# Order of the heads of x beside the context's layers: later transposes, and pairs taken step by step together

### What is the reference?

```python
def mixer_ab(h_x, h_c, w_in, w_out, lam, sub_g, rpb, lam_init, cos, sin, with_ctx_out):
    ...
    k_all = jnp.concatenate([ak_ch, ak_xh], axis=1)
    v_all = jnp.concatenate([av_ch, heads(av_x, DIFF_HEADS)], axis=1)
    a_x = block_sweep(lambda qb, start: diff_attend(qb, k_all, v_all, lam_val), aq_xh)
    a_x = diff_out(a_x, sub_g, lam_init)

    b_x = neighbourhood_attention(bq_x, bk_x, bv_x, bk_c, bv_c, rpb)
    out_x = jnp.concatenate([a_x, b_x], axis=-1) @ w_out
    ...
def second_block(...):
    ...
        if ctx_out:
            ctx = ctx + mod_c[2] * o_c
            h_c = modulate(rmsnorm(ctx, norm_g[layer, 1]), mod_c[3], mod_c[4])
            ctx = ctx + mod_c[5] * swiglu_2(h_c, ffn_w1[layer], ffn_w3[layer], ffn_w2[layer])
```

### What does the change do?

For heads of kind `diff` and `near` of part 1 (the heads of `x`; `roomy` in the code), the steps of both members are put side by side: both scores, both exponentials, both scalings. The waits by the planner's clock become 0.8 us between the two scores and between the two scalings, 1.2 us between the exponentials; 2.5 instead of 2.0 us after the last exponential, and 3.5 instead of 1.5 us ahead of the transposes. The single heads (one member) get the 2.5 and the 3.5 us alone. All other heads keep their order and waits.

```diff
--- before.py
+++ after.py
@@ -457,7 +457,7 @@
     def head(self, name, nk, qbs=2, members=1, bias=False, sub=False, **spec):
 
         self.heads[name] = dict(nk=nk, qbs=qbs, members=members, bias=bias, sub=sub, **spec)
-        u = 0.43 * nk / 256
+        u, roomy = 0.43 * nk / 256, spec["kind"] in ("diff", "near") and spec["part"]
 
         def chain():
             if spec["kind"] == "near" and bias:
@@ -469,26 +469,30 @@
                 t.end = ("s", name, 1, 0)
                 self.put("loads", ("bias", hd))
             self.pt.take(("pt", name), self.ptc, True)
+            together = range(members) if roomy else None
             for qb in range(qbs):
-                for m in range(members):
-                    self.bank(("s", name, qb, m), self.bgc, True)
-                    self.put("s", name, qb, m, cost=2 * u if spec["kind"] == "mem" else u + 0.43 * bias)
-                    if qb == qbs - 1 and m == members - 1:
-                        self.scored.add(name)
-                    yield 1.5
-                    if m == 0:
-                        self.pp.take(("pp", name, qb), self.ppc, True)
-                    else:
-                        self.tmp.take(("tmp", name, qb, m), self.tmpc, True)
-                    self.small[name, qb, m] = 4 * (self.n["small"] % 32)
-                    self.n["small"] += 1
-                    self.put("e", name, qb, m)
-                    self.banks.let(("s", name, qb, m))
-                    yield 2.0
-                    self.put("n", name, qb, m)
-                    if m:
-                        self.tmp.let(("tmp", name, qb, m))
-                    yield 1.5
+                for some in [together] if roomy else [[m] for m in range(members)]:
+                    for m in some:
+                        self.bank(("s", name, qb, m), self.bgc, True)
+                        self.put("s", name, qb, m, cost=2 * u if spec["kind"] == "mem" else u + 0.43 * bias)
+                        if qb == qbs - 1 and m == members - 1:
+                            self.scored.add(name)
+                        yield 0.8 if roomy and m < members - 1 else 1.5
+                    for m in some:
+                        if m == 0:
+                            self.pp.take(("pp", name, qb), self.ppc, True)
+                        else:
+                            self.tmp.take(("tmp", name, qb, m), self.tmpc, True)
+                        self.small[name, qb, m] = 4 * (self.n["small"] % 32)
+                        self.n["small"] += 1
+                        self.put("e", name, qb, m)
+                        self.banks.let(("s", name, qb, m))
+                        yield 1.2 if roomy and m < members - 1 else 2.5 if roomy else 2.0
+                    for m in some:
+                        self.put("n", name, qb, m)
+                        if m:
+                            self.tmp.let(("tmp", name, qb, m))
+                        yield 0.8 if roomy and m < members - 1 else 3.5 if roomy else 1.5
                 self.bank(("t", name, qb), self.bgc)
                 self.put("t", name, qb, cost=u)
                 self.pp.let(("pp", name, qb))
```

### Where does the old version spend its time?

The page is one execution under the profiler, slowest core; times in us unless marked ns, Lnnn a source line. Parts: engine busy times, 40 slices in busy tenths (PEclk is TensorE's granted clock), DMA queues, the critical chain, the costliest instruction groups (busy, mean ns, idle before and its releaser), DMA issues.

```text
span 3752.3 us, 56647 instructions
## 1 busy us (share of the span) xinstructions
PE 3393.5 (90%) x24449; PEld 3109.0 (83%) x24449; DVE 2407.9 (64%) x3048; ACT 1875.9 (50%) x2195; POOL 0.2 (0%) x4
## 2 busy tenths in 40 slices
PE   7978979989689789999999999798678989999798
PEld 6968979989689679999999999676467789985598
DVE  6756745567567468888888888633565455555455
ACT  5453434445544257777777777322355444334343
POOL 0000000000000000000000000000000000000000
PEclk9989989999899789999999999898789899999899
DMA  6423455444234489899899898422322344531153
GB/s 242 160 89 119 150 202 181 173 158 152 94 109 169 167 322 355 332 349 350 335 353 350 330 357 337 166 79 101 135 84 87 132 153 155 179 118 37 45 190 114
DMA packets 102671, 723.49 MB, mean 193 GB/s; under 512 B 11664, under 2 KB 13328, under 8 KB 16528
## 3 DMA queue, kind: packets, MB, share of 16 engines
q1 hardware_dynamic: 102416, 719.80, 51.5%
HBM read 718.71 MB, written 1.05 MB: 192 GB/s over the span
## 4 chain that ended last, share of the span: by engine, by line
PE 77%; DVE 11%; ACT 7%; DMA 3%; issue 2%; SPq 0%; DVEq 0%; ACTq 0%
PE PS L1319 13%; PE PS L1321 13%; PE PS L1320 13%; PE PS L1272 6%; PE PS L1270 6%; PE PS L1271 6%; DVE WL L1995 3%; PE PS L1569 3%; ACT WH L1631 3%; PE PS L1567 3%; PE PS L1568 3%; PE PS L1386 2%; PE PS L1415 2%; PE PS L1349 1%; PE PS L1403 1%
## 5 line engine op out<-in xcount | busy, mean ns | idle before, releaser
L1995 DVE TENSOR_TENSOR WL<-RAW,WH 128x2048 fp32r<-128x2048 f32 (+2 forms) x425 | 958.7, 2257 | 640.6 <-ACT WH L1631 639.5
L1631 ACT ACTIVATE WH<-RAW 128x2048 fp32r<-128x2048 f32 (+2 forms) x425 | 799.3, 1882 | 286.4 <-PE PS L1321 185.7
L1319 PE MATMUL PS<-PH,WH 128*128 128x256 f32 x2464 | 719.1, 292 | 37.9 <-issue 8.6
L1320 PE MATMUL PS<-PL,WH 128*128 128x256 f32 x2464 | 704.1, 286 | 0.0
L1321 PE MATMUL PS<-PH,WL 128*128 128x256 f32 x2464 | 703.7, 286 | 0.0
L1995 DVE TENSOR_TENSOR WL<-F,WH 128x2048 fp32r<-128x2048 f32 x212 | 485.9, 2292 | 98.1 <-ACT WH L1631 97.3
L1319 PE MATMUL PS<-HPH,WH 128*128 128x256 f32 (+1 forms) x1648 | 501.3, 304 | 32.8 <-DVE HPL L2078 12.8
L1319 PEld LDWEIGHTS PS<-PH,WH 128*128 128x128 f32 x2464 | 479.1, 194 | 46.3 <-issue 26.4
L1320 PE MATMUL PS<-HPL,WH 128*128 128x256 f32 (+1 forms) x1648 | 484.1, 294 | 0.0
L1321 PE MATMUL PS<-HPH,WL 128*128 128x256 f32 (+1 forms) x1648 | 483.7, 294 | 0.0
L1320 PEld LDWEIGHTS PS<-PL,WH 128*128 128x128 f32 x2464 | 479.5, 195 | 1.4
(11 more groups left out here) (371 smaller groups left out, 5297.4 us busy)
## 6 DMA issues: line engine op xcount, KB each, us to landing
F<-in_moe_w SPq DMA_DIRECT2D x210, 1024.0 KB, 4.9
RAW<-in_ffn_w SPq DMA_DIRECT2D x130, 1024.0 KB, 4.8
RAW<-in_moe_w SPq DMA_DIRECT2D x126, 1024.0 KB, 5.1
RAW<-in_w_in SPq DMA_DIRECT2D x64, 1024.0 KB, 4.8
RAW<-in_ada_w SPq DMA_DIRECT2D x23, 1024.0 KB, 5.9
F<-in_ada_w SPq DMA_DIRECT2D x19, 1024.0 KB, 12.1
RAW<-in_w_kv SPq DMA_DIRECT2D x16, 1024.0 KB, 4.7
RAW<-in_w_in_ab SPq DMA_DIRECT2D x12, 1024.0 KB, 5.1
```

The source lines that it names most:

```text
L1319: T_.matmul(out, lh, rh, start=first, stop=False)
L1320: T_.matmul(out, lh, rl, start=False, stop=False)
L1631: S.activation(mem["WH"][:, t.s % NHL, 0:m], v.raws[t.slot][:, 0:m], ACT.Copy).then_inc(*ac.done("w_hi", t.s))
L1995: V.tensor_tensor(mem["WL"][:, t.s % NHL, 0:m], v.raws[t.slot][:, 0:m], mem["WH"][:, t.s % NHL, 0:m].bitcast(F32), sub).then_inc(*dv.done( ...
```

### How fast was the old version?

| | |
|---|---|
| median of 3 runs | 3756.11 us (3749.3 to 3759.41) |
| the profiled execution, its own time | 3754.05 us |
| its span in the profile | 3752.3 us |
| PE busy | 3393.5 us (90%) |
| DVE busy | 2407.9 us (64%) |
| ACT busy | 1875.9 us (50%) |
| mean granted TensorE clock | 0.941 |
| chain that ended last | PE 77%, DVE 11%, ACT 7%, DMA 3%, issue 2% |

### What was predicted before the run?

The prediction took TensorE's in-order stream to bound the re-ordered stage (274.5 us busy of 321.0). It summed 3756 - 18 (waits) - 3 (clock) + 5 (bank waits) = 3740 us, 8 times in 10 between 3718 and 3760 us.

### Did it help?

The edit hardly moved the run time (-0.42%).

The kernel with the change takes 3736.7 us (median of 20 runs, 3726.05 to 3755.25) against 3751.45 us before (20 runs, 3747.21 to 3759.41). The ratio is 0.9958, 95% interval 0.9948 to 0.9968, or 15.8 us of 3751.45.

A forecast was written before the change was run, and what follows sets the result against it.

The forecast's parts named there:

- That mechanism: Stage at 2683 to 3004 us: 18 of 38.4 us of TensorE idle ahead of the heads' transposes would go.
- the step: Between scaling and transpose: roughly one more part of a weight block, hiding 1.4 us or more; mean wait 3.2 us.
- The clock: TensorE in the stage: clock granted was 0.88; a denser stream may get some back, 3 us.
- New waits: Pairs of heads: two members hold two PSUM banks at once, which may cost 5 us in new waits for banks.
- The sum: Whole kernel: 3756 - 18 - 3 + 5 = 3740 us.
- Pairs and single heads: Waits ahead of transposes: 18.8 us in 5 for pairs until 2840 us, 19.5 us in 7 for single heads after.
- it removes no instruction: The re-ordered stage: the change adds and removes no instruction.
- The way to the other side: Single heads overrun the context's first two products: 15 us uncovered, 10 bank waits, 10 regained, 3771 us; slower by over 0.3%: 0.12.

### Why was the prediction right, and which of its terms were not?

**The cause of the gain.** TensorE waited less for VectorE at the heads' transposes, and its mean granted clock rose beside it. In the stage of the context's layers the idle time ahead of them fell from 38.9 to 16.6 us, and the stage from 373.7 to 353.6 us at equal work; over 20 runs each the kernel took 3736.7 us instead of 3751.45, a ratio of 0.9958 (0.9948 to 0.9968). The prediction had named these waits (38.4 us of them, in its slightly other window) as what the change would cut, and put 18 us on it; measured, 22.3 us. That mechanism was right, and its size a little small.

**How the waits come about: the step was half right.** The prediction counted how much of a weight block lies between scaling and transpose. It did say that the rest would return because VectorE and ScalarE are held up by weight splits; it did not see that this largely decides which transposes wait. Each weight tile (1 MB) is split by ScalarE into a high and by VectorE into a low part, in the fixed order of the planner's list. A scaling put soon after a weight tile is announced there stands, in VectorE's order, behind a split, and the split waits for ScalarE's half. In the trace of before a scaling ran 6 us after its exponential was done for that reason, and TensorE idled 4.7 us. Over the eight kernels traced, 81.6 of the 93.1 us of single-head waits stood behind such a scaling. With the order of before, and the single heads' scalings only held back until late in a tile, the idle ahead of the single heads' transposes fell from 20.1 to 3.5 us and the kernel was at least as fast as with the change itself (ratio 0.9931, 0.9913 to 0.9949), though the transposes stood hardly further behind the scalings (3.2 us by the planner's clock, 3.0 before). Distance helps as well: with the scalings put right behind a tile's announcement but the transposes 4.3 and 5.1 us behind them, 8.5 us of idle were left and the ratio was 0.9928 (0.9908 to 0.9947).

**The clock: too small.** The prediction put 3 us on TensorE's clock. Its busy time for the same 2,081 matmuls fell by 10.7 us, at a granted clock of 0.93 instead of 0.91. In the single heads' part, with equal matmuls, the clock was 0.93 with 20.1 us of these waits and 0.98 with 3.5, where the scalings were held back; the part was 28.3 us shorter for 16.6 us of waits less, 1.7 us for each.

**New waits: too small, and others than named.** The prediction put 5 us on waits for PSUM banks. The waits other than at the transposes rose by 13.2 us, from 10.7 to 23.9. Waits for a bank hardly moved: the one behind the copy of a modulation row (`MROW`) went from 4.4 to 3.2 us, and two small ones came in, 0.4 us behind another copy of the modulation (`MOD`) and 0.7 us of a transpose behind a norm (`R`). What grew is a pair's norm waiting for ScalarE's square (5.8 us, not there before), the context's norm sums (4.1 to 6.8), a low part of the hidden layer (0.7 to 4.3) and the transposed probabilities (1.5 to 3.4). The pairs' two banks at once cost nothing that shows.

**The sum.** 18 + 3 - 5 came to 16 us and 15.8 us were measured, but the terms are 22.3 + 10.7 - 13.2, which give 19.8 of the stage's 20.1 us in the profiled executions. Three terms too small cancelled; the nearness of the total is partly luck. The 4.3 us between the stage's 20.1 and the kernel's 15.8 are not accounted for; single executions of one kernel differ by more than that.

**Pairs and single heads: the halves do not add up.** The prediction treated both kinds alike. With the change made for the single heads alone the kernel was 23 us faster (ratio 0.9938, 0.9916 to 0.9959). Made for the pairs alone it brought nothing that can be measured (0.9994, 0.9981 to 1.0006): the pairs' waits fell from 18.8 to 4.3 us, but shorter pairs let the single heads start at another place in the tiles, where they waited 24.5 us instead of 20.1 at a clock of 0.92, and the waits other than at transposes rose from 10.7 to 20.6 us. So these 14.5 us less at the pairs brought no gain by themselves. Conversely, taking the members together with the last waits as they were, which leaves the single heads' steps alone, cut the single heads' waits from 20.1 to 1.6 us and gave 22 us (0.9941, 0.9925 to 0.9957). The longer waits alone gave 21 us (0.9943, 0.9924 to 0.9961). So where an edit of this kind happens to put the later heads can outweigh what it does to the heads that it was meant for.

**Fewer table loads are not the cause.** ScalarE's table loads in the stage fell from 38 to 28 with the change, where the prediction had said that it removes no instruction. But the pairs' change alone has 22 and no gain, and the single heads' alone has 36 and gains 23 us.

**The way to the other side** was an overrun of the single heads past the context's first two products, with bank waits on top. It did not come: the last product of a head's probabilities with its values starts at 2997.2 us, and 58.8 us of the stage follow it (53.2 before).

**What stays open.** The single heads' part alone has a lower ratio than the whole change, as have the longer waits alone and the members together alone, but all three intervals overlap that of the whole. Of the six orders only the one with the scalings right behind the announcement lies just below it (0.9908 to 0.9947 against 0.9948 to 0.9968), from another set of runs. Whether it truly beats the change, and if so why by more than its 3 us fewer single-head waits, is not settled. How the pairs would do with their scalings held back like this was not tried, and whether it was distance that cut the pairs' own waits was not tested apart. Nor was a run made that holds the clock and takes only the idle time away, so the split of the gain between the two rests on traces.

### What carries over to other kernels?

When background work is woven into a dense stream on in-order engines, place a step by the large in-order jobs around it (here the weight splits of 2.3 us on VectorE and 1.9 us on ScalarE), not only by its distance to the step before it. Measure each part of such a re-ordering with the rest in place, since a part that shortens its own waits can move later work onto worse places. And expect idle time on TensorE to cost more than its length: here 16 to 17 us of it less went with 27 to 28 us of time, 1.7 us for each.

### What did the runs show of the hardware?

Waits of at most 5.6 us each on TensorE, scattered over the 205 to 243 us from the first single head to the stage's end, went with a lower mean granted clock: 0.92 with 24.5 us of them ahead of the single heads' transposes, 0.93 with 20.1, 0.95 with 11.6, 0.98 with 8.5 or less.

A switch of ScalarE's table cost 1283 ns on average, over the 38 in the stage before. At 2900.83 us in that trace it began 0.02 us after the instruction ahead of it and ended 0.01 us before the next. The Trainium skill, "ScalarE: Activation LUTs", section "What ACT_TABLE_LOAD costs", gives the same 1283 ns for the load, and about 2.66 us for a whole switch with a drain; these rows show the load and no drain beside it.

The runs of the kernel spread more after the change (3726 to 3755 us over 20 runs) than before (3747 to 3759), and in one pair of executions 10.4 us of difference lay in unchanged code. A stage cut out between two marks was the better measure of what the order does.
